# Moving sixteen modulation tiles from the attentions to the end of the expert stages

**Profile.** The page is one execution under the profiler, slowest core; times in us unless marked ns, Lnnn a source line. Parts: engine busy times, 40 slices in busy tenths (PEclk is TensorE's granted clock), DMA queues, the critical chain, the costliest instruction groups (busy, mean ns, idle before and its releaser), DMA issues.

```text
span 2239.2 us, 30303 instructions
## 1 busy us (share of the span) xinstructions
PE 1909.1 (85%) x11974; PEld 1133.6 (51%) x11974; DVE 718.7 (32%) x1806; ACT 389.4 (17%) x865; POOL 41.3 (2%) x47
## 2 busy tenths in 40 slices
PE   4978888999999996699867998888884976899994
PEld 2434434666666653344434654444552754466652
DVE  1666655211111011761555111001113375422111
ACT  2225521000000001211431000000002122111111
POOL 0000000000000001100000000000001000000001
PEclk9989998999999998899988999999997998899997
DMA  8526704699999997722845899999996436479993
GB/s 274 194 75 224 228 0 150 262 426 426 429 425 427 428 426 272 270 73 75 299 190 189 365 426 427 427 426 426 428 425 215 163 138 238 163 298 423 423 423 127
DMA packets 134560, 656.32 MB, mean 293 GB/s; under 512 B 17625, under 2 KB 23232, under 8 KB 88927
## 3 DMA queue, kind: packets, MB, share of 16 engines
q1 hardware_dynamic: 114848, 621.42, 69.0%
q10 hardware_dynamic: 17342, 25.65, 3.3%
q0 software_dynamic: 2304, 8.39, 1.1%
HBM read 629.22 MB, written 26.21 MB: 293 GB/s over the span
## 4 chain that ended last, share of the span: by engine, by line
PE 56%; DMA 26%; DVE 10%; ACT 3%; issue 2%; POOL 1%; ACTq 0%; SPq 0%; POOLq 0%; DVEq 0%
DMA ring<-in_w_dram 22%; PE PS L1043 10%; PE PS L809 8%; PE PS L1084 6%; PE PS L1019 6%; PE PS L987 5%; PE PS L1051 4%; DMA ring<-in_w_up_e_dram 3%; PE PS L734 3%; PE PS L1090 2%; PE PS L749 1%; PE PS L1182 1%; PE PS L938 1%; PE PS L915 1%; PE PS L868 1%
## 5 line engine op out<-in xcount | busy, mean ns | idle before, releaser
L1043 PE MATMUL PS<-ring,WK 128*64 128x256 f32 x3968 | 448.5, 381 | 37.6 <-DMA ring<-in_w_dram 34.8
L1043 PEld LDWEIGHTS PS<-ring,WK 128*64 128x64 f32 x3968 | 276.8, 137 | 192.4 <-DMA ring<-in_w_dram 52.2
L2083 DVE TENSOR_TENSOR WK<-PS,WK 128x256 f32<-128x256 f32 x80 | 34.0, 425 | 802.4 <-PE PS L1043 655.9
L1019 PE MATMUL PS<-WK,QT 128*128 128x128 f32 x2048 | 248.1, 282 | 8.3 <-DVE WK L2046 8.3
L1019 PEld LDWEIGHTS PS<-WK,QT 128*128 128x128 f32 x2048 | 239.0, 196 | 26.1 <-issue 17.3
L1084 PE MATMUL PS<-ring,WK 128*64 128x512 f32 x1008 | 229.2, 596 | 25.6 <-DMA ring<-in_w_dram 23.6
L1284 ACT ACTIVATE V<-PS 128x512 f32<-128x512 f32 (+3 forms) x120 | 76.6, 638 | 847.9 <-PE PS L1084 640.8
L809 PE MATMUL PS<-ring,HT 128*128 128x512 f32 x512 | 223.7, 592 | 0.0
L809 PEld LDWEIGHTS PS<-ring,HT 128*128 128x128 f32 x512 | 95.4, 190 | 111.0 <-issue 111.0
L1084 PEld LDWEIGHTS PS<-ring,WK 128*64 128x64 f32 x1008 | 71.0, 137 | 143.3 <-issue 134.6
L2072 DVE COPY WK<-PS 128x1024 f32<-128x1024 f32 x48 | 58.8, 1225 | 199.4 <-PE PS L1019 199.4
(11 more groups left out here) (302 smaller groups left out, 1777.2 us busy)
## 6 DMA issues: line engine op xcount, KB each, us to landing
ring<-in_w_dram SPq DMA_DIRECT2D x187, 2048.0 KB, 23.9
ring<-in_w_mod_dram SPq DMA_DIRECT2D x24, 2048.0 KB, 8.3
ring<-in_w_gate_e_dram SPq DMA_DIRECT2D x30, 1024.0 KB, 14.2
ring<-in_w_up_e_dram SPq DMA_DIRECT2D x30, 1024.0 KB, 16.8
ring<-in_w_down_e_dram SPq DMA_DIRECT2D x15, 2048.0 KB, 19.3
ring<-in_w_ada_dram SPq DMA_DIRECT2D x12, 2048.0 KB, 9.5
ybuf<-V ACTq DMA_DIRECT2D x128, 128.0 KB, 7.5
ring<-in_w_in_c_dram SPq DMA_DIRECT2D x6, 2048.0 KB, 19.0
```

The lines of the kernel that those rows point to most:

```text
L1019: ins = pe.matmul(PS[:, B_T + k // 4, (k % 4) * P:(k % 4) * P + P], lhsT=Q4[:, t, k * P:(k + 1) * P], rhs=PICK[:, t, :], start=(t == 0), s ...
L1043: ins = pe.matmul(PS[64 * h:64 * h + 64, B_H1 + g, 0:256], lhsT=XT[:, k, 64 * par:64 * par + 64], rhs=wv[:, k, 256 * h:256 * h + 256], sta ...
L2083: dve.tensor_tensor(AH[:, 0:256].rearrange("p (j n) -> p j n", j=2), by_row(PS[:, B_H3, 0:256]), by_row(S1[:, 0:256]), ALU.mult).then_inc( ...
```

**Starting point.**

- median of 3 runs: 2245.61 us (2239.2 to 2248.37)
- profiled execution: 2240.93 us, span 2239.2 us
- TensorE busy: 1909.1 us, 85% of the span
- VectorE, ScalarE, GpSimd busy: 718.7, 389.4, 41.3 us
- DMA: 656.32 MB, mean 293 GB/s
- chain that ended last: TensorE 56%, DMA 26%, VectorE 10%, ScalarE 3%

**Reference program.**

```python
for l in range(2):
    mod = silu(c) @ w_mod[l] + b_mod[l]              # 6 x 1024 columns: 12 tiles of 512
    sh1, sc1, gt1, sh2, sc2, gt2 = split(mod, 6)     # the same for the context
    x = x + gt1 * mixer(modulate(x, norm_mix[l], sh1, sc1))
    tokens = modulate(x, norm_ffn[l], sh2, sc2)      # layer 0: context tokens too
    x = x + gt2 * hier_moe(tokens)                   # 32 experts, top 2, width 512
# third layer: the same with w_ada (12 tiles), a convolution beside its attention,
# and experts of width 256

def modulate(x, g, shift, scale):
    return rms_norm(x, g) * (1 + scale) + shift

def hier_moe(h):                                     # end of it:
    y = yb.reshape(n_rows, d)[dest] * sw[:, None]    # rows gathered and weighted
    return zeros_like(h).at[stok].add(y)
```

**Modification.** Modulation tiles 12 to 19 are computed after the last expert of layer 0, and 24 to 31 after the last expert of layer 1 (`TAIL_MODS`). The attentions keep 8, 4 and 4 tiles, spaced wider. SyncE no longer waits for the gathers before it loads the next weights. VectorE adds the gated rows to x in place of GpSimd. One normalization bank, the rope table's sine, and the place of some waits move accordingly.

```diff
+        TAIL_MODS = [(12, 20), (24, 32), (36, 36)]
...
-        mod_tiles(4, 16)
+        mod_tiles(4, 12)
...
         moe_tiles(0, 96)
+        mod_tiles(*TAIL_MODS[0])
...
-        mod_tiles(16, 28)
+        mod_tiles(20, 24)
...
         moe_tiles(1, 96)
+        mod_tiles(*TAIL_MODS[1])
...
-        mod_tiles(28, 36)
+        mod_tiles(32, 36)
...
-            return (KT if n < 16 else QT)[:, at:at + 512]
+            return (QT if 20 <= n < 24 or n >= 32 else KT)[:, at:at + 512]
...
-        MOD_IN = [{2 + 2 * i: 4 + i for i in range(12)}, {2 + i: 16 + i for i in range(12)}, {1 + i: 28 + i for i in range(8)}]
+        MOD_IN = [{2 + 4 * i: 4 + i for i in range(8)}, {2 + 3 * i: 20 + i for i in range(4)}, {1 + 2 * i: 32 + i for i in range(4)}]
...
-        XT_BANKS = [(6, 7), (3, 5)]
+        XT_BANKS = [(4, 7), (3, 5)]
...
# SyncE, at the end of each expert stage
-                if mo.m < 2:
-
-                    for c in range(mo.C):
-                        sp.wait_ge(sem(mo.s(f"rb{c}")), mo.n(f"rb{c}", 32))
...
# GpSimd, after the gathers
-                for c in range(mo.C):
-                    pool.wait_ge(sem(mo.s("gated")), mo.n("gated", c + 1))
-                    pool.tensor_tensor(X[:, c, :], X[:, c, :], fetched(c, 0), ALU.add).then_inc(sem("x_upd"), 1)
...
# TensorE
+            def mods(lo, hi):
+
+                for n in range(lo, hi):
+                    mod_tile(n)
+                    if n > lo:
+                        mod_cols(n - 1)
+                mod_cols(hi - 1)
...
             experts(moes[0])
+            mods(*TAIL_MODS[0])
             norm_T(1)
...
             experts(moes[1])
+            mods(*TAIL_MODS[1])
...
# ScalarE, in experts(), after the last expert
+                lo, hi = TAIL_MODS[mo.m]
+                taken = lo
+
+                def raws(n):
+                    nonlocal taken
+                    while taken < min(n, hi):
+                        mod_raw(taken)
+                        taken += 1
+
+                raws(lo + 2)
+                if mo.m == 1:
+                    act.wait_ge(sem("ang"), 1)
+                    act.activation(rope2[:, :, :, :], ang[:, :, :, :], ACT.Sin).then_inc(sem("rope2"), 1)
+                raws(lo + 3)
                 for c in range(mo.C):
                     act.wait_ge(sem(mo.s(f"rb{c}")), mo.n(f"rb{c}", 32))
                     act.activation(fetched(c, 0), fetched(c, 0), ACT.Copy, scale=wt[:, c, 0:1]).then_inc(sem(mo.s("weighted")), 1)
+                    raws(taken + 1)
+                if mo.m < 2:
+                    squares((4, 2)[mo.m], XU[mo.m], WK[:, 0:1024])
+                raws(hi)
...
# VectorE
-                    dve.tensor_tensor(r0, r0, row_at(gate_row[c // 2]), ALU.mult).then_inc(sem(mo.s("gated")), 1)
+                    dve.tensor_tensor(r0, r0, row_at(gate_row[c // 2]), ALU.mult).then_inc(sem("dve_step"), 1)
+                    dve.wait_ge(sem("dve_step"), w.next("dve_step"))
+                    dve.tensor_tensor(X[:, c, :], X[:, c, :], r0, ALU.add).then_inc(sem("x_upd"), 1)
...
             experts(moes[0])
+            mod_out((1, 0, 16), done=TAIL_MODS[0][1])
             chunk_rstd(4)
             norm(1)
...
+            mod_out((2, 0, 16), done=TAIL_MODS[1][1])
             chunk_rstd(2)
             norm(2)
```

More of the change, by code:

```diff
@@ L288, in __init__ @@
                 self.events = dict(h_ready=2 * c, hT=2 * c, hT_out=2 * c, logits=1, oh=1, ranks=1, lx=1, le=1, picked=17, pick_step=34,
-                                   route=1, rb0=32, rb1=32, rb2=32 * (c == 4), rb3=32 * (c == 4), weighted=c, gated=c, t_done=16, xt=16,
+                                   route=1, rb0=32, rb1=32, rb2=32 * (c == 4), rb3=32 * (c == 4), weighted=c, t_done=16, xt=16,
                                    used=3 * self.steps, y_out0=16 * self.steps, y_out1=16 * self.steps)
@@ L513, in build @@
         NORM_AT = [0, 4, 8]
-        XT_BANKS = [(6, 7), (3, 5)]
+        XT_BANKS = [(4, 7), (3, 5)]
         P_IN, B_IN = 15 * 16, 20 * 16
-        MODN = [1, 2, 3]
+        MODN = [1, 3, 5]
         PD0 = [0, 20, 44]
@@ L786, in heads_T @@
                     nonlocal nt
+                    if nt == first[2]:
+                        pe.wait_ge(sem("ht_dve"), NORM_AT[l] + len(NORM[l]))
                     if nt == first[2] + 1:
@@ L905, in probs_T, with values @@
                     ins.then_inc(sem("pT_done"), 1)
-                def values(q):
+                def values(q, mod):
                     u = units[2 * q]
+                    if q:
+                        pe.wait_ge(sem("o_out"), 2 * q)
+                    if mod is not None:
+                        mod_cols(mod)
                     pe.wait_ge(sem("pt_dve"), 2 * q + 2)
                     pe.wait_ge(sem("pt_act"), 2 * q + 2)
-                    if q:
-                        pe.wait_ge(sem("o_out"), 2 * q)
                     for j in range(u.nk // P):
@@ L923, in attend_ab @@
                         probs_T(a - 1)
-                    if a - 1 in MOD_IN[0]:
-                        mod_cols(MOD_IN[0][a - 1])
                     if a >= 3 and a % 2:
-                        values((a - 3) // 2)
+                        values((a - 3) // 2, MOD_IN[0].get(a - 1))
                     if a in MOD_IN[0]:
@@ L1544, in _ @@
             experts(moes[0])
-            squares(4, XU[0], WK[:, 0:1024])
             norm(1)
@@ L1557, in _ @@
             experts(moes[1])
-            act.wait_ge(sem("ang"), 1)
-            act.activation(rope2[:, :, :, :], ang[:, :, :, :], ACT.Sin).then_inc(sem("rope2"), 1)
-            squares(2, XU[1], WK[:, 0:1024])
             norm(2)
@@ L1642, in _, with mod_out @@
             dve.wait_ge(sem("pcol"), 1)
-            def mod_out(*parts):
+            def mod_out(*parts, done=None):
                 last = parts[-1]
-                dve.wait_ge(sem("mod_done"), 12 * last[0] + last[2] // 4)
+                dve.wait_ge(sem("mod_done"), done or 12 * last[0] + last[2] // 4)
                 for m, lo, hi in parts:
@@ L2151, in _ @@
             attend_ab()
-            mod_out((0, 16, 48), (1, 0, 16))
+            mod_out((0, 16, 48))
             row(0, GT1, 0)
@@ L2166, in _ @@
             attend(1)
-            mod_out((1, 16, 48), (2, 0, 16))
+            mod_out((1, 16, 48))
             row(1, GT1, 0)
```

**Forecast.** The prediction had TensorE and the weight stream alternate as the bound. Savings of about 21 us less about 17 us added gave net -4 to -7 us, so 2239 us, range 2226 to 2253.

**Effect.** Change in run time: +0.61%.

The changed kernel takes 2260.38 us (median of 4 runs, 2254.43 to 2262.72) against 2246.99 us for the kernel before (4 runs); the ratio is 1.0061 with a 95% interval of 1.0034 to 1.0088. It is slower, by about 13 us or 0.6%. 2239 us had been forecast, 2253 us at most. The profiled execution has a span of 2252.6 us against 2239.2.

What follows compares the result with a forecast made beforehand.

Steps and rivals of the forecast that it cites:

- The attentions, forecast at 17 us less: Three attentions: moving modulation tiles out saves 8 us in the first, about 6 in the second, 3 in the third.
- price of 0.78 us for a tile: Second attention: an iteration with a tile takes 5.29 us, without 4.51; removing 8 tiles at 0.78 us saves about 6 us.
- The hand-overs in the gaps between ScalarE and TensorE: Gaps after expert stages: a copy and modulation vectors add 3 us in the first, three tiles after the squares 10 in the second.
- Weights beside the last store and the gather: Tails of the expert stages: weights streaming beside the last store and gather make the store land later, adding 2 us each.
- way to a slower kernel: Both gaps: the stream holds up the gathers by some 8 us each on top, giving 2258 us; chance of slower 0.18.
- only shift: Expert stages before the gaps: limited by weights at their end, they merely move in time; no cost was given.
- The add on VectorE in place of GpSimd: Three tails: the x update takes 1.2 us in place of 2.34, saving 1 to 2 us each, 4 together.

Runs made afterwards that it cites:

- no tiles in the gaps: Kernel before, with SyncE's wait for the gathers removed and the add to x moved to VectorE, all modulation tiles left in the attentions: 2248.94 us, ratio 1.0031.

**Why the prediction was wrong.**

**The main cause** of the 13 us by which the kernel became slower is the landing of the moved tiles' weights. The sixteen tiles, 33.6 MB of weights, were moved from the attentions, where the DMA engines had time (busy share 0.54 in the first, 0.70 in the second, 0.53 in the third), into the two gaps between an expert stage and the next layer, where they had to come in on top of the gathers. A gap is counted here from the start of the last expert's matmuls to the first transpose of the normalized x. Eight tiles of 2 MB are 16.8 MB, 43 us at the 393 GB/s that ran there, and the gather adds 4.19 MB, 11 us; the first gap had been 39.5 us long. (Five of the eight tiles had been issued when it began, so these 54 us are an upper bound for what was left to land in it.) So the last tiles landed late, and with them came the last gathered chunk's weighting, the modulation vectors and the next layer.

With the same matmuls, copies and columns but an eighth of the bytes the gaps fell from 56.1 and 49.7 us to 41.1 and 39.5, that is by 25 us of the 36 by which they had grown (15 of 17 in the first, 10 of 19 in the second), and the kernel took 2237.1 us, a ratio of 0.9982 to the kernel before against 1.0054 and 1.0061 with all bytes. How much the bytes cost differs with the chip and the trace (16 to 18 us by the ratios, 23 by the medians, 25 in the traces); sign and place do not. Fewer bytes also let the gathers land sooner, and this run does not separate the two effects. That ScalarE copies each tile ahead of the next gathered chunk made the late tiles delay x as well; no run changed that order, but in the first gap the last tile's matmuls ended at 915.91, only 1.7 us before the last square (917.62), so another order alone would give, as an estimate, no more than some 2 us there.

**The attentions, forecast at 17 us less: right in the sum, by luck in the split.** 8, 6 and 3 us had been said for the three. The first is 3.2 us shorter in the trace, the second 4.7. In the third, attention and expert stage have to be taken together: from the first transposes of the layer to the last matmul it took 483.4 to 485.1 us in four traces with eight tiles there and 474.3 to 474.5 in three with four, so 9 us less or more (6.2 of them before its output projection in the changed kernel's trace). That is 17 us, but the first gave 5 less than was said and the third 6 more; why is open, though ScalarE's slack in the first attention is a candidate. In the second attention the price of 0.78 us for a tile did not hold evenly: it took 107.2 to 111.0 us with twelve tiles, 101.3 with eight and 100.5 to 103.8 with four. The first four tiles that left gave 5.9 us or more, the last four nothing: an iteration takes 4.57 us with tiles in every third and 4.51 with none, as VectorE sets a floor.

**The hand-overs in the gaps between ScalarE and TensorE (copy, tile, copy behind the last square), forecast at 3 and 10 us: right in kind and nearly in size.** In the run with an eighth of the bytes the last square to the first normalized chunk takes 6.1 us in the first gap and 10.8 in the second, where the kernel before took 3.4 and 3.2, so 2.7 and 7.6 us more. The reason is the order on ScalarE: one copy in the first and three in the second gap stand behind the squares, and the last two of the three each wait for a tile's matmuls. That this order causes it is read from the timeline; no run changed the order.

**Weights beside the last store and the gather, forecast at 2 us in each of two tails: too little, 10 us in all.** The kernel before with the wait for the gathers removed and the add moved to VectorE took 2248.9 us; with the wait back, 2234.3. In their traces the expert stages with their gaps differ by 7.4 and 2.6 us, and in the first gap the store takes 7.8 us instead of 4.0 to release the gather, and the gather 9.8 instead of 6.7 to bring the first rows. The forecast allowed for the store alone, and had the gathers only in its way to a slower kernel. Of the other differences between these two runs, 3.8 us lie in the second attention, where the code is the same (last section). The Trainium skill, page "DMA: Bandwidth & Descriptors", section "Issuing engines are not separate DMA queues", says that transfers started by ScalarE, SyncE or GpSimd run on the same 16 DMA engines and interleave whichever engine started them. The trace agrees: a 128 KB store's median to landing went from 2.3 to 5.4 us and a gather's from 5.2 to 8.9 us once weights were in flight.

**The step that failed.** The forecast added up engines (matmuls, copies, vectors) and one latency for the store, and had no term for the landing of the tiles: their bytes stood at nothing. It called the expert stages "limited by weights at their end" and then said that they "only shift". But in the gap behind such a stage the stream has to fill the ring again. Before the change the DMA engines moved 12.67 MB in 50 us of it, 253 GB/s, and only 7 MB more would have fitted at 393, where eight tiles are 16.8 MB. The term left out measured 25 us in the gaps of the traces and 16 to 18 us by the ratios, more than the 14 us that the range allowed on that side. The forecast's own way to a slower kernel, that the stream would hold up the gathers by 8 us in each gap, gave 2258 us. That is close to the measured 2260.4 by luck: held-up stores and gathers are the smaller part, 10 us in both gaps together.

**The add on VectorE in place of GpSimd, forecast at 1 to 2 us in each of three tails, 4 together: right in sign, half the size.** Alone it made the kernel faster, 2234.3 us, 0.9957 (0.9944 to 0.9970), with 3.5, 2.1 and 2.2 us less in the two gaps and at the end. Beyond the shorter add (1.23 us against 2.34), VectorE itself is faster without GpSimd at work. From the timeline of the kernel before, then of the run with the add alone:

```profile
892.70 2.34 POOL L709 TENSOR_TENSOR X<-X,QT 128x1024 f32<-128x1024 f32 x1 [0.53 <-DVE QT L2127]
893.07 3.05 DVE L2124 SCALAR_TENSOR_TENSOR QT<-QT,wt 128x1024 f32<-128x1024 f32 x1 [0.45 <-ACT QT L1530]
```

```profile
891.01 1.23 DVE L2125 TENSOR_TENSOR X<-X,QT 128x1024 f32<-128x1024 f32 x1
...
892.15 1.28 DVE L2120 SCALAR_TENSOR_TENSOR QT<-QT,wt 128x1024 f32<-128x1024 f32 x1
```

The same operation takes 3.05 us beside GpSimd's add and 1.28 us without it. The Trainium skill, page "SBUF — State Buffer", section "SBUF: two separate sides", describes a pair of ports that VectorE and GpSimd share as an exclusive lock, with the loser blocked for a whole instruction when a VectorE instruction has two inputs in SBUF and the GpSimd one reads SBUF. The trace agrees: the VectorE operation that began 0.37 us after GpSimd's add ended 1.08 us behind it, little less than the 1.28 us that it takes alone.

**The sum, once more.** Tiles out of the three layers' attentions -17 us, bytes in the gaps +25, hand-overs +10, the stream beside store and gather +10, the add on VectorE -8, and -5 that belongs to the start: about +15 by parts that were measured in different runs and overlap, against +13 in the two traces. With half the tiles in each gap the gaps were 43.7 and 35.8 us and the kernel took 2243.5 us, no different from before: the gains in the attentions there just pay for store, gather and hand-overs.

**What to carry to other kernels.**

Before work that brings its own weights is moved into a gap where TensorE idles, divide its bytes, plus those that already flow there, by the rate that the trace shows, and compare that with the gap: here 43 us of tiles were put into 39.5 us. With four tiles in each gap, 21 us, TensorE waited 0.4 us for a tile in the first gap in place of 14.6. A gap behind a stage that is bound by its stream (414 GB/s from 400 to 860 us here) may be time for TensorE and yet not for the DMA engines. And a small store or gather that everything waits for can be worth a pause of the bulk stream: putting one wait back made the kernel 14.6 us faster, of which 10 us lie in the expert stages and their gaps.

**What the runs showed of the hardware.**

Two things that had not been expected. First, identical modulation tiles ran at two speeds at the start, at a granted clock of 1.00 both times. From the timelines, the kernel before and then the changed one:

```profile
24.79 3.64 PE L734 MATMUL PS<-ring,cond 128*32 128x512 f32 x16
```

```profile
23.76 1.92 PE L731 MATMUL PS<-ring,cond 128*32 128x512 f32 x16
```

Sixteen matmuls on four groups of columns took 3.64 or 1.92 us; this made up the 5 us by which the changed kernel's trace is ahead at the first projection, and why a run takes one or the other stays open. It is not this operation alone: the eight matmuls that turn a tile into columns took 1.84 to 1.87 us or 1.05 there. Every one of the seven traces begins at the slow pace and changes to the fast one, at about 22 us in the changed kernel's trace, at 28 to 35 us in five others, and at 40 us in that of the kernel before.

Second, the same attention code took 107.2 us in one kernel and 111.0 in another. These are windows over the stretch after its first scores, first the kernel before and then the one with no tiles in the gaps (window, length, busy us and count of TensorE, its weight loads, VectorE, ScalarE and GpSimd, granted clock, DMA share, GB/s):

```profile
1072.00:1078.00 6.00, 4.61 (x27) 2.28 (x29) 3.88 (x9) 2.63 (x8) 0.00 (x0) 0.79 0.01 2
```

```profile
1075.00:1081.00 6.00, 4.37 (x14) 2.47 (x15) 4.31 (x9) 1.93 (x5) 0.00 (x0) 0.50 0.10 37
```

TensorE had just been idle for 3.9 us in both; the granted clock then stood at 0.50 (1.2 GHz) for all of the six microseconds in the slower one and at a mean of 0.79 in the other. The run with the add alone has 0.76 in the same place and 107.2 us. What decides it was not tried, and differences of 3 to 4 us between attentions of single traces should be read with that in mind.
